# The keys are turned after both memory K pieces, the scores come after the first memory V piece, and the last branch is merged earlier in VectorE's order

### What is the reference?

```python
h = rms_norm(x, norm_mix)
b_c, c_c, x_c, q, k, v, mq, g = jnp.split(h @ w_in, cuts, axis=-1)
y_conv = (b_c * causal_dwconv(c_c * x_c, conv_w)) @ w_br_conv
a = sliding_window_attention(rms_norm(q, q_norm), rms_norm(k, k_norm), v, rel_bias, sinks)
y_attn = a @ w_br_attn
mk, mv = jnp.split(rms_norm(mem, norm_mem) @ w_mem_kv, 2, axis=-1)   # 256 tokens, width 512 each
y_mem = memory_attention(rms_norm(mq, mq_norm), rms_norm(mk, mk_norm), mv) @ w_br_mem
merged = g_conv * y_conv + g_attn * y_attn + g_mem * y_mem           # g_* = sigmoid(g + b_gate)
x = x + merged @ w_o
up = causal_dwconv(rms_norm(x, norm_ffn) @ w_up, ffn_conv_w, ffn_conv_b)
gt, val = jnp.split(up, 2, axis=-1)
x = x + (silu(gt) * val) @ w_down
```

### What was edited?

On TensorE, `kT` is transposed after both pieces of the memory K projection instead of between them, and the first memory V piece is projected before the scores instead of after them. The banks follow that order. VectorE takes `kT` after the bias and not before it, splits both pieces of `mq` before the scores, splits the first `conv` piece where the second `mq` piece was, and takes `mq` ahead of a low part. ScalarE splits the first `conv` piece before the exponentials, and scales the probabilities later, after the `mq` and `mkT` takes. In the merge, VectorE no longer splits ahead to the fourth `wo` piece before the last branch is merged (`lead=1` instead of the default 3).

```diff
@@ -115,13 +115,13 @@
     result("q")
     BANKED.extend([("mk", 0), ("mk", 1)])
     piece("mk", "piece", 0)
+    piece("mk", "piece", 1, finishes=[("mk", 0), ("mk", 1)])
     result("kT")
-    piece("mk", "piece", 1, finishes=[("mk", 0), ("mk", 1)])
+    BANKED.extend([("mv", 0), ("mv", 1)])
+    piece("mv", "piece", 0)
     for g in range(NKV):
         for pair in range(GQA // 2):
             result("score", g, pair)
-    BANKED.extend([("mv", 0), ("mv", 1)])
-    piece("mv", "piece", 0)
     piece("mv", "piece", 1, finishes=[("mv", 0), ("mv", 1)])
     raw("mq")
     result("mkT", 0)
@@ -556,15 +556,17 @@
 
             pe.wait_ge(gain_split, 4)
             ps = [bank_for(("mk", t)) for t in range(2)]
-            project_memory("mk", 0, ps)
+            for part in range(2):
+                project_memory("mk", part, ps)
             pe.wait_ge(k_normed, 1)
             kT_bank = bank_for(("kT",))
             for t, (a, b) in enumerate(TILES):
                 last = nc.tensor.transpose(kT_bank[:, a:b], k_n[0:b - a, t, :], ident[0:b - a, 0:b - a])
             signal(("kT",), last)
-            project_memory("mk", 1, ps)
-
-
+
+
+            mv_banks = [bank_for(("mv", t)) for t in range(2)]
+            project_memory("mv", 0, mv_banks)
             wait_taken(pe, ("kT",))
             wait_taken(pe, ("q",))
             for g in range(NKV):
@@ -577,9 +579,7 @@
                     signal(("score", g, pair), last)
 
 
-            ps = [bank_for(("mv", t)) for t in range(2)]
-            for part in range(2):
-                project_memory("mv", part, ps)
+            project_memory("mv", 1, mv_banks)
             pe.wait_ge(own_split, 1)
             project(("mq",), own_hi, own_lo)
             pe.wait_ge(mk_normed, 2)
@@ -800,23 +800,22 @@
                     at_h = slice(h * MHD, (h + 1) * MHD)
                     nc.scalar.activation(mk_n[:, t, at_h], mk_tok[:, t, at_h], ACT.Square,
                                          accum_out=one_stat("mk", t * MH + h)).then_inc(mk_squares, 1)
+            split_to("conv", 0, "piece", 0)
             act_.wait_ge(maxed, 1)
             for h in range(NH):
                 nc.scalar.activation(probs[:, h, :], probs[:, h, :], ACT.Exp, bias=top[:, h:h + 1],
                                      accum_out=den[:, h:h + 1])
             nc.scalar.activation(sink_e, sink_e, ACT.Exp).then_inc(expd, 1)
-            split_to("conv", 0, "piece", 0)
             for t in range(2):
                 take(("mv", t), mv_t[:, t, :], bank[BANK[("mv", t)]][:, :], one_stat("mem", t))
+            split_to("conv", 0, "piece", 1)
+            take_raw(("mq",), x_root)
+            take(("mkT", 0), mkT[:, 0:2, :].rearrange("p a c -> p (a c)"), bank[BANK[("mkT", 0)]][:, :], param("mk_gain"))
+            split_to("conv", 1, "piece", 1)
             act_.wait_ge(recip, 1)
             for h in range(NH):
                 ins = nc.scalar.activation(probs[:, h, :], probs[:, h, :], ACT.Copy, scale=den[:, h:h + 1])
             ins.then_inc(probs_ready, 1)
-            split_to("conv", 0, "piece", 1)
-            split_to("conv", 1, "piece", 0)
-            take_raw(("mq",), x_root)
-            take(("mkT", 0), mkT[:, 0:2, :].rearrange("p a c -> p (a c)"), bank[BANK[("mkT", 0)]][:, :], param("mk_gain"))
-            split_to("conv", 1, "piece", 1)
             split_to("conv", 2, "piece", 0)
             take(("raw", ("conv", 0)), conv_c, bank[BANK[("raw", ("conv", 0))]][0:TC, :], one_stat("x", 0, TC))
             split_to("conv", 2, "piece", 1)
@@ -1094,7 +1093,6 @@
                 ins = by_head(k_n[0:b - a, t, :], kv_tok[0:b - a, t, 0:KV], stats("k", b - a)[:, t * NKV:(t + 1) * NKV], HD)
             ins.then_inc(k_normed, 1)
             split_to("mv", "piece", 1)
-            take_feature_gain(("kT",), kT, "k_gain")
 
 
             dve.wait_ge(relflip_in, 16)
@@ -1103,7 +1101,8 @@
                 ins = nc.vector.tensor_tensor(bias[:, :, a:b], rel_flip[:, :, a:b][:, :, ::-1],
                                               mask[:, a:b].unsqueeze(1).broadcast_to([T, NH, b - a]), ALU.add)
             then(ins)
-            split_to("mq", "piece", 0)
+            take_feature_gain(("kT",), kT, "k_gain")
+            split_to("mq", "piece", 1)
 
 
             for g in range(NKV):
@@ -1123,7 +1122,7 @@
             then(nc.vector.tensor_tensor(top, top, sink, ALU.max))
             then(nc.vector.tensor_scalar(top, top, -1.0, None, ALU.mult))
             nc.vector.tensor_tensor(sink_e, sink, top, ALU.add).then_inc(maxed, 1)
-            split_to("mq", "piece", 1)
+            split_to("conv", 0, "piece", 0)
             dve.wait_ge(mk_squares, 2 * MH)
             mean("mk", MHD)
             dve.wait_ge(expd, 1)
@@ -1139,8 +1138,8 @@
             wait_taken(dve, ("raw", ("mq",)))
             head_squares(tok[0:T, r, :], stats("mq", T), squared[0:T, :])
             mean("mq", MHD)
+            take_feature_gain(("mq",), mqT.rearrange("p a c -> p (a c)"), "mq_gain")
             split_to("conv", 1, "piece", 1)
-            take_feature_gain(("mq",), mqT.rearrange("p a c -> p (a c)"), "mq_gain")
             split_to("conv", 2, "piece", 0)
             for a in range(2):
                 name = ("mscore", a)
@@ -1232,7 +1231,7 @@
                 split_past("branch", *key, "piece", 0)
                 if n:
                     merge(*BRANCHES[n - 1])
-            split_past("wo", 0, "piece", 0)
+            split_past("wo", 0, "piece", 0, lead=1)
             merge(*BRANCHES[-1])
 
 
```

### What does the profiler show before the change?

One profiled execution on the slowest core, in us unless ns is written; L12 is line 12 of the kernel. 1 busy time (PEld: TensorE's weight loads), 2 busy tenths in 40 slices (PEclk: granted clock), 3 DMA queues, 4 the chain that ended last, 5 costly groups with the idle time before them and its releaser, 6 DMA issues.

```text
span 255.6 us, 3010 instructions; the slowest of 8 cores (252.2 to 255.6 us)
## 1 busy us (share of the span) xinstructions
PE 235.4 (92%) x1080; PEld 146.5 (57%) x1080; DVE 206.7 (81%) x219; ACT 180.5 (71%) x254; POOL 37.6 (15%) x44
## 2 busy tenths in 40 slices
PE   0599968999999999999999979999999999999793
PEld 0337646787656556756566645546566466576550
DVE  0316799575499999998859996999999999999934
ACT  2314872496994978888858893949969899999400
POOL 0010620010040200000000000030332223445100
PEclk9999995999999999999999999999999999999999
DMA  6999999998999778999999999999999999997301
GB/s 163 229 390 314 349 309 364 332 338 296 306 329 328 278 263 303 303 296 305 328 329 326 367 338 347 337 370 345 319 353 337 340 351 332 342 309 282 117 6 41
DMA packets 12297, 76.77 MB, mean 300 GB/s; under 512 B 1422, under 2 KB 1784, under 8 KB 3834
## 3 DMA queue, kind: packets, MB, share of 16 engines
q1 hardware_dynamic: 11760, 75.44, 88.2%
q10 hardware_dynamic: 522, 1.14, 1.7%
HBM read 76.04 MB, written 0.27 MB: 298 GB/s over the span
## 4 chain that ended last, share of the span: by engine, by line
PE 47%; DVE 30%; issue 6%; ACT 5%; ACTq 0%
DVE stage_lo L991 20%; PE bank L467 12%; PE bank L468 12%; PE bank L469 12%; ACT w_hi L725 3%; PE bank L695 2%; DVE taps L1271 2%; PE bank L504 2%; PE bank L703 2%; PE bank L480 1%; DVE up_t L1277 1%; PE bank L704 1%; DVE taps L1274 1%; ACT attention L813 1%; PE bank L618 1%
## 5 line engine op out<-in xcount | busy, mean ns | idle before, releaser
L991 DVE TENSOR_TENSOR stage_lo<-stage,w_hi 128x2048 fp32r<-128x2048 f32 (+1 forms) x65 | 144.7, 2251 | 11.8 <-ACT w_hi L725 11.5
L725 ACT ACTIVATE w_hi<-stage 128x2048 fp32r<-128x2048 f32 (+1 forms) x65 | 120.0, 1878 | 5.7 <-DMA stage<-w_mq_dram 4.4
L467 PE MATMUL bank<-w_hi,h_hi 128*66 128x512 f32 (+1 forms) x192 | 77.3, 403 | 1.9 <-DVE h_lo L1228 1.6
L468 PE MATMUL bank<-stage_lo,h_hi 128*66 128x512 f32 (+1 forms) x192 | 75.7, 394 | 0.0
L469 PE MATMUL bank<-w_hi,h_lo 128*66 128x512 f32 (+1 forms) x192 | 75.6, 394 | 0.0
L467 PEld LDWEIGHTS bank<-w_hi,h_hi 128*66 128x66 f32 (+1 forms) x192 | 26.4, 138 | 19.0 <-DVE h_lo L1228 2.0
L469 PEld LDWEIGHTS bank<-w_hi,h_lo 128*66 128x66 f32 (+1 forms) x192 | 26.2, 137 | 18.2
L468 PEld LDWEIGHTS bank<-stage_lo,h_hi 128*66 128x66 f32 (+1 forms) x192 | 26.3, 137 | 15.3 <-issue 0.3
L928 POOL TENSOR_TENSOR stat<-stat,neg_half 128x2 f32<-128x2 f32 (+3 forms) x7 | 13.1, 1881 | 146.8 <-DVE stat L1024 146.8
L743 ACT ACTIVATE tok<-bank,stat 66x512 f32<-66x512 f32 x14 | 9.6, 688 | 15.3 <-PE bank L480 9.3
L954 POOL TENSOR_TENSOR act<-up_t 128x128 f32<-128x128 f32 x11 | 11.0, 1000 | 50.5 <-ACT up_t L898 50.5
(11 more groups left out here) (128 smaller groups left out, 222.7 us busy)
## 6 DMA issues: line engine op xcount, KB each, us to landing
stage<-w_up_dram SPq DMA_DIRECT2D x22, 1024.0 KB, 9.1
stage<-w_gate_dram SPq DMA_DIRECT2D x12, 1024.0 KB, 6.9
stage<-w_down_dram SPq DMA_DIRECT2D x8, 1024.0 KB, 9.3
stage<-w_conv_dram SPq DMA_DIRECT2D x6, 1024.0 KB, 27.7
stage<-w_branch_dram SPq DMA_DIRECT2D x6, 1024.0 KB, 6.3
stage<-w_o_dram SPq DMA_DIRECT2D x4, 1024.0 KB, 7.9
stage<-w_q_dram SPq DMA_DIRECT2D x4, 512.0 KB, 11.4
stage<-w_mk_dram SPq DMA_DIRECT2D x2, 1024.0 KB, 19.2
```

What stands on the lines that cost most here:

```text
L467: nc.tensor.matmul(dst, x_hi, hi, start=first, stop=False)
L468: nc.tensor.matmul(dst, x_hi, lo, start=False, stop=False)
L725: nc.scalar.activation(w_hi[:, s % SPLIT_SLOTS, 0:WIDTH[PIECES[n]]], staged(n), ACT.Copy).then_inc(hi_ready, 1)
L991: nc.vector.tensor_tensor(stage_lo[:, n % STAGE_SLOTS, part], staged(n), w_hi[:, s % SPLIT_SLOTS, part].bitcast(f32), ALU.subtract).then_i ...
```

### What were the times without the change?

| what | value |
|---|---|
| time, median of 2 runs | 258.12 us (257.68 to 258.56) |
| the profiled execution's own time | 257.43 us |
| its span, slowest core (core 2) | 255.6 us |
| spans of cores 0 to 7 | 252.8, 252.2, 255.6, 253.0, 255.3, 253.7, 254.5, 253.0 us |
| mean granted clock of cores 0 to 7 | 0.999, 1.0, 0.987, 0.992, 0.993, 0.993, 0.993, 0.993 |
| TensorE matmul busy | 235.4 us (92%) |
| TensorE weight load busy | 146.5 us (57%) |
| VectorE busy | 206.7 us (81%) |
| ScalarE busy | 180.5 us (71%) |
| GpSimd busy | 37.6 us (15%) |
| DMA | 76.77 MB, mean 300 GB/s |

### What happened to the run time?

Faster: a run takes 2.4% less time than it did.

The change made the kernel faster: 251.28 us against 257.34 us before, a ratio of 0.9758 with a 95% interval of 0.9741 to 0.9775, so 2.4%: 6.2 us by the ratio, 6.1 between the medians.

What follows compares the result with a forecast made beforehand. TensorE was taken to bound the kernel from about 30 us. Core 2's 255.6 us less 2.9 (keys), 2.9 (clock) and 1.6 (merge) gives 248.2, plus 1.8 outside the span and some tenths: 251.0 us, range 249.3 to 254.3.

Steps and rivals of the forecast that it cites:

- The 2.9 us wait for the keys: TensorE's wait for the normalised keys between the two memory K pieces; the second K piece fills it, so 2.9 us go.
- said to be long ready: The low part of the second memory K piece, claimed ready long before TensorE takes it in the first wait; no size.
- The wait at the memory scores: At the memory scores the prediction had TensorE's input arriving only 0.2 us early; no gain was counted there.
- The prediction's sum: Spans: core 2, 255.6 - 2.9 - 2.9 - 1.6 = 248.2 us; core 0, 252.8 - 2.9 - 1.6 = 248.3 us.
- About 2.9 us were said to be lost to the clock on core 2: Behind the keys wait, 39 to 45 us, clock 0.51: about 6 x 0.49 = 2.9 us lost, expected back.
- The merge's wait of 1.6 us: TensorE's wait for the low part of the merged branches; a 2.29 us split moves after the last branch, so it goes.
- some 5 us earlier: VectorE and ScalarE must run this much earlier up to the memory scores; the reordering seems to allow it.
- The stated counter-case: VectorE and ScalarE's chain does not move, TensorE stops at the memory scores, clock falls: about 255.5 us; within 2% given 0.18.
- some tenths: Amount by which the median lies above the profiled run, added to the span with 1.8 us outside it.

### Why was the prediction right?

**The main cause.** Between the two memory K pieces, TensorE stood idle for 2.2 to 2.9 us waiting for the normalised keys, and on six of the eight cores its clock then fell to the half rate. The change fills this wait with the second K piece and the next one with a V piece, and moves ScalarE's and VectorE's work so that they follow. That is worth 1.8% (4.7 us): with only the merge's part of the change undone the kernel took 252.78 us, ratio 0.9819 to the kernel before. The merge's order is worth the other 1.5 us: alone it gave 256.29 us, ratio 0.9941. Together 0.9819 x 0.9941 = 0.9761, and 0.9758 was measured. Distances below are counted from the first matmul of the memory K projection, since the cores reach it at different times.

**The 2.9 us wait for the keys was to go.** It did. In the trace after, TensorE is busy all the way from the memory K projection to the memory scores. The low part of the second K piece, said to be long ready, was done 1.6 to 2.2 us before TensorE took it: enough, but not long. On core 0, where the clock had not fallen, 222.6 us to the end became 217.9 us, 4.7 us less. A wait here costs somewhat more than its row of idle time, since matmuls that follow each other overlap (each lasts 0.4 us, and they start 0.23 us apart). Around the wait for the keys (2.76 us idle on this core) the starts were 3.16 us apart, which makes 2.9 us. The wait at the memory scores, a row of 0.2 us, was 0.4 us by the same count. The prediction's sum gave it nothing. The remaining 1.4 us come behind the memory scores, where the merge is.

**About 2.9 us were said to be lost to the clock on core 2, and the clock was to hold.** It held: after the change all eight cores show 1.00 there and lie within 0.1 us of each other. The loss was somewhat smaller than said: core 2 was 2.7 us behind cores 0 and 1 (225.3 against 222.6 us), of which 0.1 us is its longer wait. The prediction took the missing share of the clock, 0.49 of 6 us, for the time lost, but at full clock the matmuls start every 0.23 us and at half clock every 0.43 us, so that only 0.46 of the stretch is lost (1 - 0.23 / 0.43). With twelve matmuls of no use put into the wait, and nothing else, the time fell from 257.9 to 255.66 us (ratio 0.9910), with the clock at 1.00 on every core from 39 to 45 us: that is 2.3 us for the clock alone, and it shows that the idle time ahead of it made it fall. By the ratios 2.4 us of the 4.7 are then left for the waits, against 3.3 us in core 0's trace; the intervals of the ratios and the different starts of the cores leave about 1 us open between the two. The Trainium skill, "TensorE: Matmul & The Clock Gate", section "What's actually happening", says that a gate lets through either half or all of the pulses, giving 1.2 or 2.4 GHz, with the half rate as the resting state. The trace before agrees on the two levels: the granted clock around this wait is 0.50 or 1.00.

**The merge's wait of 1.6 us was to go.** It did. The merge's order alone gained 1.5 us (256.29 us), and undoing it alone cost 1.5 us (252.78 us). Counted in the traces it is 1.3 to 1.4 us, as a new wait of 0.2 us came where TensorE turns the updated `x`.

**VectorE and ScalarE had to run some 5 us earlier too, and the reordering was said to seem to allow it.** This was the least certain step, and it was right: the memory scores came 6.1 us earlier on core 2 (46.3 to 40.2 us) and 3.3 us earlier on core 0. Without the reordering, TensorE's new order gave only 256.96 us (ratio 0.9957): it lost 2.5 us where it turns `mq`, as ScalarE scaled the probabilities (2.87 us) and split two more pieces ahead of taking `mq`, and 0.9 us at the memory scores. With the reordering on VectorE but ScalarE's order of before, the whole gain was gone (256.83 and 257.29 us), as VectorE waited 5.6 us for a high part. And with the scores left ahead of the V pieces, TensorE waited 1.3 to 2.5 us for `kT` and the time was 255.85 us. No run had TensorE's and ScalarE's new orders with VectorE's old one, so that what VectorE's order is worth by itself is not shown.

**The stated counter-case** put the time at 255.5 us if the chain did not move, TensorE stopped at the memory scores, the clock fell there and only the merge's gain and a little more were kept. Its price is borne out roughly: TensorE's order alone and the merge alone multiply to 0.9957 x 0.9941 = 0.9898, an estimate of 254.7 us. Its place is not: without the reordering TensorE stopped first where it turns `mq` (2.5 us), and the clock fell around that wait, on four of the eight cores.

**What was mis-sized, and luck.** The sum gave spans of 248.2 us for core 2 and 248.3 us for core 0, and took these for the kernel's; the slowest span was 249.2 us. Counted from the first memory K matmul the forecast for core 2 came out (248.2 - 30.3 = 217.9 us, measured 217.85 us), but partly because its errors cancel: the clock (2.9 us against 2.6) and the merge (1.6 against 1.4) were put too high, the memory scores (nothing against 0.4) and the wait for the keys (its row of 2.9 against 3.0 by the starts) too low. And once the cores are equal behind that point, the slowest is the one whose loads let it start last (31.4 us on core 7), and not core 2 with 30.3 us. That 1 us was left out. It was made up by the "some tenths" by which the median was taken to lie above the profiled run: they were 0.15 us after (251.28 against 251.13), where the sum leaves 0.9 us for them (251.0 - 1.8 - 248.3). The 251.0 us forecast and the 251.28 us measured are so close partly by luck.

### What carries over to other kernels?

An idle stretch of TensorE costs its own length and, where the clock falls behind it, a second price that the length does not set: in the kernel before, 1.5 to 1.6 us on five cores and 2.6 us on core 2, behind waits of 2.2 to 2.9 us; with the scores ahead of the V pieces, 3.1 us behind a wait of 1.9 us. So price a wait with the clock of the stretch behind it, on every core, since the time is that of the slowest. To see what a wait costs, fill it with matmuls of no use: here that took away the fall and left the wait, and so separated the two parts in one run. When TensorE is moved ahead, walk the orders of the other engines up to the next point where TensorE needs them: here the same move was worth 1.1 us without them and, the merge apart, 4.7 us with them. And count spans from a common instruction before they are compared.

### What did the runs show that was not expected?

- The fall of the clock is not settled by the length of the wait alone. In the kernel before, waits of 2.8 us on cores 0 and 1 left the clock at 1.00, and waits of 2.2 to 2.3 us on cores 4, 5 and 6 were followed by a fall. With the scores ahead of the V pieces it held behind waits of 1.3, 1.5 and 1.9 us (cores 2, 7 and 1), and fell behind waits of 1.7 and 1.9 us (cores 5 and 0). What decides it is not shown. An execution takes as long as the slowest of its eight cores, so the mean over the cores understates the cost.
- Half a reordering can be worse than none. With TensorE's, VectorE's and the merge's new orders but ScalarE's old one the kernel took 256.8 and 257.3 us, and with TensorE's and the merge's new orders and both others old it would take 254.7 us by the estimate above. In the mixed kernel VectorE waited 5.6 us for a high part, and TensorE then 3.6 to 4.5 us for VectorE.
